# The delta rule's gates, key products, mask and turns of the next step, issued beside the main part of the present step

### What does this kernel compute?

```python
def gated_delta_rule(q, k, v, g, beta):
    ...
    gc = jnp.cumsum(g.astype(f32).reshape(bn, hn, nc, c), axis=-1)
    ...
    diff = gc[..., :, None] - gc[..., None, :]
    decay = jnp.where(incl, jnp.exp(jnp.where(incl, diff, 0.0)), 0.0)
    kb = k * beta[..., None]
    lower = jnp.where(strict, jnp.einsum('bhnid,bhnjd->bhnij', kb, k) * decay, 0.0)
    a_mat = jnp.eye(c, dtype=f32) + lower
    rhs = jnp.concatenate([v * beta[..., None], kb * jnp.exp(gc)[..., None]], axis=-1)
    sol = lax.linalg.triangular_solve(a_mat, rhs, left_side=True, lower=True, unit_diagonal=True)
    u, w = sol[..., :dv], sol[..., dv:]
    qk = jnp.einsum('bhnid,bhnjd->bhnij', q, k) * decay

    def step(state, inp):
        q_c, k_c, u_c, w_c, g_c, qk_c = inp
        v_new = u_c - jnp.einsum('bhck,bhkv->bhcv', w_c, state)
        o_c = (jnp.einsum('bhck,bhkv->bhcv', q_c * jnp.exp(g_c)[..., None], state)
               + jnp.einsum('bhij,bhjv->bhiv', qk_c, v_new))
        g_last = g_c[..., -1:]
        state = (state * jnp.exp(g_last)[..., None]
                 + jnp.einsum('bhck,bhcv->bhkv', k_c * jnp.exp(g_last - g_c)[..., None], v_new))
        return state, o_c
```

### Which lines change?

The first part of a step becomes units of its own (`first_tensor`, `first_vector`, `first_scalar`), with semaphores that both directions share. It is issued for step + 1 among the segments of the main part of step; that of step 0 is issued alone ahead. In the lists of an engine a round holds the main segments of both directions and then the first segments of both. The first part has one bank (bank 3 of its direction) in place of three, used by its products one after another. The buffers that live from one step into the next are doubled; room for it comes from slot 1 of the weight ring. So the loads of the first experts wait for the end of the delta rule and begin with expert 1. The semaphores for the weights of overflow blocks are fewer.

```diff
+FIRST_PE = (("decay",), (), ("qk",), (), ("kk",), (), ("QKT",), (), ("LT",), ())
+FIRST_DVE = (("bg",), ("decay",), (), ("QK",), (), ("strict", "L"), (), (), (), ())
+FIRST_ACT = ((), ("eg", "decay"), (), (), (), (), (), ("QKT",), (), ("LT",))
...
+        spare = [m.ring[1][:, i * 512:(i + 1) * 512] for i in range(8)] + [m.place(f"dn_spare{i}", 7168 + i * 512, 512) for i in range(2)]
+        self.twice = [{c: (self.buf[dr][c], spare[5 * dr + i]) for i, c in enumerate("bfg")} for dr in range(2)]
+        self.first_tmp = [spare[5 * dr + 3:5 * dr + 5] for dr in range(2)]
...
-    def both(unit, *args):
-
-        for step in range(TT):
-            running = [unit(*args, dr, step) for dr in range(2)]
+    def both(e, unit, first=None):
+
+        for step in range(-1, TT):
+            running = [unit(e, dr, step) for dr in range(2)] if step >= 0 else []
+            if first and step + 1 < TT:
+                running += [first(e, dr, step + 1) for dr in range(2)]
             while running:
                 running = [u for u in running if next(u, "done") != "done"]
...
+    def first_tensor(self, t, dr, step):
...
+        if step:
+            yield
+            yield
+        t.wait_ge(*V("bg"))
+        if step >= 2:
+            t.wait_ge(*self.dve(dr, step - 2, "o"))
+        t.do.matmul(bank, m.c("ones"), low, start=True, stop=True).then_inc(mine, 1)
+        yield
+        yield
+        for name, off in (("qk", 0), ("kk", 4)):
+            t.wait_ge(*A("eg"))
+            t.wait_ge(*V("QK" if off else "decay"))
+            for hd in range(4):
+                last = t.do.matmul(bank[:, hd * P:(hd + 1) * P], self.qkv[:, off + hd, cols], self.qkv[:, 4 + hd, cols], start=True, stop=True)
+            last.then_inc(mine, 1)
+            yield
+            yield
+        t.wait_ge(*V("L"))
+        self.turn(t, bank, g).then_inc(mine, 1)
+        yield
+        yield
+        t.wait_ge(*A("QKT"))
+        self.turn(t, bank, low).then_inc(mine, 1)
...
     def unit_tensor(self, t, dr, step):
...
-        t.wait_ge(*V("bg"))
-        t.do.matmul(B[0], m.c("ones"), b["a"], start=True, stop=True).then_inc(mine, 1)
-        yield
-        yield
-        if step:
-            t.wait_ge(*V("new1", step - 1))
-        for bank, off in ((B[1], 4), (B[2], 0)):
...
-        t.wait_ge(*V("L"))
-        self.turn(t, B[0], b["d"]).then_inc(mine, 1)
-        self.turn(t, B[1], b["e"]).then_inc(mine, 1)
-        yield
...
+    def first_vector(self, v, dr, step):
...
+        if step:
+            yield
+            yield
...
+        v.do.tensor_tensor(heads(low), over_heads(m.c(f"cum{dr}")), g_col.unsqueeze(2).to_broadcast([P, 4, P]), ALU.mult).then_inc(mine, 1)
+        yield
+        v.wait_ge(*A("eg"))
+        v.do.tensor_tensor(heads(decay), heads(bank), over_heads(m.c(f"bar{dr}")), ALU.add).then_inc(mine, 1)
+        yield
+        yield
+        v.wait_ge(*A("decay"))
+        v.wait_ge(*Q("qk"))
...
+        v.do.tensor_tensor(g, bank, decay, ALU.mult).then_inc(mine, 1)
+        yield
+        yield
+        v.wait_ge(*V("QK"))
+        for hd in range(4):
+            c = slice(hd * P, (hd + 1) * P)
+            last = v.do.scalar_tensor_tensor(out=decay[:, c], in0=decay[:, c], scalar=b_col[:, hd:hd + 1], in1=m.c(f"strict{dr}"),
+                                             op0=ALU.mult, op1=ALU.mult)
...
+        v.wait_ge(*Q("kk"))
+        v.do.tensor_tensor(low, bank, decay, ALU.mult).then_inc(mine, 1)
...
+    def first_scalar(self, a, dr, step):
...
+        if step:
+            yield
+            yield
+        yield
+        a.wait_ge(*Q("decay"))
...
+        a.do.activation(eg, bank, ACT.Exp).then_inc(mine, 1)
+        a.wait_ge(*self.dve_first(dr, step, "decay"))
+        for hd in range(4):
+            c = slice(hd * P, (hd + 1) * P)
+            last = a.do.activation(decay[:, c], decay[:, c], ACT.Exp, bias=self.cum[:, dr, i, hd:hd + 1], scale=-1.0)
...
+        for _ in range(6):
+            yield
+        a.wait_ge(*Q("QKT"))
+        a.do.activation(g, bank, ACT.Copy).then_inc(mine, 1)
+        yield
+        yield
+        a.wait_ge(*Q("LT"))
+        a.do.activation(f, bank, ACT.Copy).then_inc(mine, 1)
...
     def unit_pool(self, g, dr, step):
...
-        for _ in range(4):
-            yield
         if step:
             g.wait_ge(*Q("kd1", step - 1))
...
-    def sync(self, s):
-        m, S = self.m, self.m.sem
-        for e in range(3):
+    def sync(self, s, delta):
+        m, S = self.m, self.m.sem
+        for dr in range(2):
+            s.wait_ge(*delta.dve(dr, TT - 1, "o"))
+        for e in (1, 0, 2):
```

More of the change, by code:

```diff
@@ L215 @@
     "tok_turned", "tok_v", "tok_a", "states",
-    "dn_pe0", "dn_pe1", "dn_dve0", "dn_dve1", "dn_act0", "dn_act1", "dn_pool0", "dn_pool1",
+    "dn_pe0", "dn_pe1", "dn_dve0", "dn_dve1", "dn_act0", "dn_act1", "dn_pool0", "dn_pool1", "dn_pe_first", "dn_dve_first", "dn_act_first",
     "o_square", "o_reduced", "o_root", "o_normed",
@@ L1268, in marks, with first_mark @@
     return {name: i + 1 for i, name in enumerate(names)}
-UNIT_PE = marks("decay", "kk", "qk", "LT", "QKT", "sq0", "sqT0", "x0", "sq1", "sqT1", "x1", "sq2", "x2", "turn0", "w0",
-                "j0", "turn1", "w1", "j1", "U", "WT", "ws0", "o0", "kd0", "ws1", "o1", "kd1")
-UNIT_DVE = marks("bg", "decay", "QK", "strict", "L", "N", "NT", "X", "sq0", "x0", "sq1", "x1", "sq2", "x2", "j0", "j1", "WT",
+UNIT_PE = marks("sq0", "sqT0", "x0", "sq1", "sqT1", "x1", "sq2", "x2", "turn0", "w0", "j0", "turn1", "w1", "j1", "U", "WT",
+                "ws0", "o0", "kd0", "ws1", "o1", "kd1")
+UNIT_DVE = marks("N", "NT", "X", "sq0", "x0", "sq1", "x1", "sq2", "x2", "j0", "j1", "WT",
                  "new0", "fade0", "state0", "new1", "fade1", "state1", "o")
-UNIT_ACT = marks("eg", "decay", "LT", "QKT", "sqT0", "sqT1", "turn0", "w0", "turn1", "w1", "U")
+UNIT_ACT = marks("sqT0", "sqT1", "turn0", "w0", "turn1", "w1", "U")
 UNIT_POOL = marks("qe", "kd", "vb", "kb", "J0", "J1")
+FIRST_PE = (("decay",), (), ("qk",), (), ("kk",), (), ("QKT",), (), ("LT",), ())
+FIRST_DVE = (("bg",), ("decay",), (), ("QK",), (), ("strict", "L"), (), (), (), ())
+FIRST_ACT = ((), ("eg", "decay"), (), (), (), (), (), ("QKT",), (), ("LT",))
+def first_mark(table, dr, step, name):
+    per_unit = sum(len(names) for names in table)
+    at = 2 * per_unit * step
+    for names in table:
+        if name in names:
+            return at + dr * len(names) + names.index(name) + 1
+        at += 2 * len(names)
+    return None
 JOINS = ("join32", "join64")
@@ L1320, in pool, with pe_first, dve_first, act_first @@
         return self.m.sem[f"dn_pool{dr}"], step * len(UNIT_POOL) + UNIT_POOL[name]
+    def pe_first(self, dr, step, name):
+        return self.m.sem["dn_pe_first"], first_mark(FIRST_PE, dr, step, name)
+    def dve_first(self, dr, step, name):
+        return self.m.sem["dn_dve_first"], first_mark(FIRST_DVE, dr, step, name)
+    def act_first(self, dr, step, name):
+        return self.m.sem["dn_act_first"], first_mark(FIRST_ACT, dr, step, name)
     @staticmethod
@@ L1401, in tensor @@
         t.wait_ge(S["tok_a"], TT)
-        self.both(self.unit_tensor, t)
+        self.both(t, self.unit_tensor, self.first_tensor)
         for dr in range(2):
@@ L1448, in vector @@
         v.wait_ge(S["scales"], 2)
+        v.wait_ge(S["lo"], PIECE_OUT2)
         v.wait_ge(S["tok_turned"], 2 * TT)
         v.wait_ge(S["normed"], 16)
-        self.both(self.unit_vector, v)
+        self.both(v, self.unit_vector, self.first_vector)
         self.gated_rows(v)
@@ L1561, in scalar @@
             a.do.activation(self.v_tok[:, i, :], m.bank[2 * i + 1], ACT.Copy).then_inc(S["tok_a"], 1)
-        self.both(self.unit_scalar, a)
+        self.both(a, self.unit_scalar, self.first_scalar)
         for dr in range(2):
@@ L1595, in gpsimd @@
         g.wait_ge(S["normed"], 16)
-        self.both(self.unit_pool, g)
+        self.both(g, self.unit_pool)
     def per_head(self, t, bank, left, right):
@@ L1624, in turn @@
         return last
+    def first_tensor(self, t, dr, step):
+        m, bank = self.m, self.m.bank[4 * dr + 3]
+        mine = m.sem["dn_pe_first"]
+        i = self.tile(dr, step)
+        cols = slice(i * P, (i + 1) * P)
+        low, g = self.first_tmp[dr][0], self.twice[dr]["g"][step % 2]
+        V = lambda name: self.dve_first(dr, step, name)
+        A = lambda name: self.act_first(dr, step, name)
+        if step:
[23 more added lines that the diff above has]
+        yield
     def unit_tensor(self, t, dr, step):
@@ L1629, in unit_tensor @@
         mine = m.sem[f"dn_pe{dr}"]
-        i = self.tile(dr, step)
-        cols = slice(i * P, (i + 1) * P)
+        gT = self.twice[dr]["g"][step % 2]
         V = lambda name, s=step: self.dve(dr, s, name)
@@ L1635, in unit_tensor @@
         if step:
-            t.wait_ge(*V("state0", step - 1))
-        t.wait_ge(*V("bg"))
-        t.do.matmul(B[0], m.c("ones"), b["a"], start=True, stop=True).then_inc(mine, 1)
```

(117 more changed lines are left out.)

3 lines of the change are left out of this document (removed).

### Where does the old version spend its time?

How to read it: one execution, slowest core, us unless ns; L and a number is a source line. 1 busy time by engine, 2 the same in 40 slices (tenths; PEclk the granted TensorE clock), 3 DMA queues, 4 the chain that set the end, 5 groups by cost and what they waited for, 6 DMA issues and landing times.

```text
span 1953.4 us, 22515 instructions
## 1 busy us (share of the span) xinstructions
PE 1652.9 (85%) x9465; PEld 1143.2 (59%) x9465; DVE 875.5 (45%) x1298; ACT 559.3 (29%) x955; POOL 168.6 (9%) x156
## 2 busy tenths in 40 slices
PE   4979888999999978888886777758789999999982
PEld 3756555888888846556655556546445545555541
DVE  5652644554355337685767556652621111111112
ACT  2212643443244223374544223221211111111110
POOL 0005000110011003000003212200000000000000
PEclk8978789999999989999987788879799999999996
DMA  9363011213521418101200000004159999999985
GB/s 375 147 263 123 1 44 43 87 52 94 167 65 52 155 42 162 44 1 45 87 0 1 1 2 2 1 1 195 69 212 409 420 420 417 418 406 416 412 366 194
DMA packets 120153, 312.99 MB, mean 160 GB/s; under 512 B 25712, under 2 KB 73840, under 8 KB 92272
## 3 DMA queue, kind: packets, MB, share of 16 engines
q1 hardware_dynamic: 101424, 235.33, 32.6%
q10 hardware_dynamic: 14016, 71.96, 9.0%
q0 software_dynamic: 4608, 4.21, 0.6%
HBM read 305.17 MB, written 18.87 MB: 166 GB/s over the span
## 4 chain that ended last, share of the span: by engine, by line
PE 59%; DVE 17%; DMA 12%; ACT 7%; issue 4%; SPq 1%; ACTq 1%; POOL 0%; DVEq 0%; POOLq 0%
PE bank L146 9%; PE bank L147 9%; PE bank L148 9%; PE bank L2198 9%; DMA weight_ring<-w_up_dram 8%; PE bank L2147 3%; PE bank L2216 3%; DVE dn_conv L1462 2%; PE bank L425 2%; PE bank L1611 1%; DMA expert_up<-w_up_dram 1%; PE bank L796 1%; DVE w_lo L350 1%; PE bank L767 1%; DVE dn_c L1748 1%
## 5 line engine op out<-in xcount | busy, mean ns | idle before, releaser
L2198 PE MATMUL bank<-weight_ring,residual_T 128*64 128x512 f32 x768 | 230.1, 605 | 23.0 <-DMA weight_ring<-w_up_dram 15.2
L2198 PEld LDWEIGHTS bank<-weight_ring,residual_T 128*64 128x64 f32 x768 | 76.3, 139 | 149.7 <-issue 147.5
L2430 DVE TENSOR_TENSOR hidden<-hidden,bank 128x256 f32<-128x256 f32 x32 | 13.5, 421 | 300.5 <-ACT hidden L2493 300.5
L146 PE MATMUL bank<-mlp_hT_hi,w_mlp_hi 128*128 128x512 f32 x352 | 138.4, 393 | 9.7 <-DVE mlp_hT_lo L456 9.7
L350 DVE TENSOR_TENSOR w_mlp_lo<-weight_ring,w_mlp_hi 128x1024 fp32r<-128x1024 f32 (+1 forms) x60 | 79.8, 1332 | 133.5 <-ACT w_mlp_hi L343 133.5
L147 PE MATMUL bank<-mlp_hT_lo,w_mlp_hi 128*128 128x512 f32 x352 | 137.6, 391 | 0.0
L148 PE MATMUL bank<-mlp_hT_hi,w_mlp_lo 128*128 128x512 f32 x352 | 137.4, 390 | 0.0
L146 PE MATMUL bank<-hT_hi,w_hi 128*128 128x512 f32 (+2 forms) x272 | 117.1, 430 | 21.0 <-DVE hT_lo L454 8.4
L350 DVE TENSOR_TENSOR w_lo<-weight_ring,w_hi 128x1024 fp32r<-128x1024 f32 x60 | 75.9, 1274 | 110.0 <-ACT w_hi L343 110.0
L2216 PE MATMUL bank<-expert_down,hidden 128*64 128x512 f32 x512 | 116.0, 592 | 0.5 <-ACT hidden L2497 0.5
L2198 PE MATMUL bank<-expert_up,residual_T 128*64 128x512 f32 x256 | 113.3, 595 | 0.0
(11 more groups left out here) (415 smaller groups left out, 3281.5 us busy)
## 6 DMA issues: line engine op xcount, KB each, us to landing
expert_down<-w_down_dram ACTq DMA_DIRECT2D x64, 1024.0 KB, 12.9
weight_ring<-w_gate_dram SPq DMA_DIRECT2D x48, 1024.0 KB, 8.5
weight_ring<-w_up_dram SPq DMA_DIRECT2D x48, 1024.0 KB, 18.0
weight_ring<-mod_w_dram SPq DMA_DIRECT2D x12, 2048.0 KB, 10.8
weight_ring<-w_in_dram SPq DMA_DIRECT2D x11, 2048.0 KB, 8.9
weight_ring<-ffn_up_dram SPq DMA_DIRECT2D x20, 1024.0 KB, 7.7
expert_up<-w_gate_dram SPq DMA_DIRECT2D x16, 1024.0 KB, 17.3
expert_up<-w_up_dram SPq DMA_DIRECT2D x16, 1024.0 KB, 21.9
```

Source lines behind the costliest of these rows:

```text
L146: t.do.matmul(out, lhs[0], rhs[0], start=first, stop=False)
L2198: last = t.do.matmul(bank[half * CAP:(half + 1) * CAP, :], src[:, k, at:at + CAP], sides[half][:, k], start=k == 0, stop=k == DC - 1)
```

### How long did it take before?

| what | value |
|---|---|
| median of three runs | 1945.57 us (1943.18 to 1958.16) |
| the profiled execution's own time | 1955.35 us |
| its span in the profile | 1953.4 us |
| TensorE matmul (PE) busy | 1652.9 us, 85% |
| VectorE (DVE) busy | 875.5 us, 45% |
| ScalarE (ACT) busy | 559.3 us, 29% |
| GpSimd (POOL) busy | 168.6 us, 9% |
| granted TensorE clock, mean | 0.915 |

### Faster or slower?

Run time went up by 1.6%.

The changed kernel takes 1974.65 us (median of four runs, 1973.77 to 1979.80) beside 1951.87 us for the kernel before (1943.18 to 1958.80 in the same runs). The ratio is 1.0156, with a 95% interval from 1.0121 to 1.0191: slower by 1.2% to 1.9%. The medians differ by 22.8 us; beside 19 further runs of the kernel before (median 1946.81 us) it is 27.8 us. The profiled execution took 1974.31 us, its span is 1972.0 us.

The account below looks back on a forecast made before the run. The delta rule was taken as a chain hopping between VectorE, TensorE and ScalarE, no engine bounding it alone. Gaining 2.5 us a step, 7.5 for three, less 2.5 in step 0, netted 5 to 6: 1940 us, range 1922 to 1951.

Parts of the forecast that it names:

- the moved work: First-part segments placed among the main part's doublings and joins: their waits cost 12 us of 14.7 per step, gaining 2.5.
- What is taken away: First part of the delta rule, L1736 to L1760: 14.7 us leave the chain in three of four steps, 44 us.
- The wait for the second doubling: Second doubling's matmuls wait for L1736 and its matmuls: about 4 us per step, both directions.
- The chain of exponentials: ScalarE's exponentials run one direction after the other, with VectorE waiting inside the round: about 3.9 us per step.
- The query and key products: Masked query products and the key products behind them: about 1.3 us per step.
- Mask and L: Mask and L, twice (1.14 + 0.69), in a join that waits about half of that: about 2 us per step.
- The transposes: Transposes of the moved first part: about 1 us per step.
- Step 0: First step of the delta rule, its first part alone on one bank: loses about 2.5 us.
- The strongest way to slower: Shared semaphores and single bank stall the main part for 20 us a step rather than 12, making 1964 us.

### Why was the prediction wrong?

It forecast 1940 us, 5 to 6 us less than the 1945.57 us of the kernel before; the measured time was 1974.65 us beside 1951.87 us before, slower by 1.2% to 1.9%. **Main cause:** the moved first parts cost more beside the main parts than they had cost between the steps, because their segments wait inside each engine's fixed order and the main part's ready work stands behind them. With the same operations issued in rounds where their inputs are ready, the kernel took 1933.46 us, 41.2 us less; in the profiles 31.4 us of that lie between the first doubling's copies and the second join. The second cause is GpSimd: with its four products held back until VectorE's masked matrices N, NT and X are made, it took 1961.12 us, 13.5 us less. With both edits it took 1916.05 us. Two steps of the prediction failed. It priced the moved work at 12 us a step, and this cost 15.3 to 17.0 us, the excess mostly in the wait for the first join (put at 2 us, grown by 5.2). And it put GpSimd at nothing without a reason, which cost 4.2 us in each of three steps.

Point by point, by the second step of the changed kernel and the third of the kernel before where nothing else is said:

- **What is taken away: right.** The prediction said that 14.7 us of first part leave the chain in three steps, 44 us. The profile after has no such stretch, and 14.7 us are gone from each of three steps, 44.0 us.
- **Where the cost lies: right in kind.** It said that the moved segments stand in the doublings and that their waits hold up what is behind them. The wait for the second doubling was put at 4 us and grew by 4.4. The chain of exponentials was put at 3.9 and grew by 4.7. The query and key products were put at 1.3 and added 1.4.
- **The join: the step of the sum that was mis-sized.** Mask and L were put at 2 us; the stretch to the first join grew by 5.2 us. The mask was priced at 1.14 us for either direction, but beside GpSimd's join product the second took 3.23 us (the trace before already had one mask at 4.06 us beside GpSimd's products), and TensorE's queue had the transpose that needs it ahead of the join's matmuls. The transposes, put at 1 us, added 1.7 in the second join. In sum the moved work cost 17.0 us from the first doubling's copies to the second join, not 12, and 15.3 us in the third step, where the granted clock was higher (0.92, not 0.82). Issued where its inputs are ready, it cost 6.1 us.
- **The step that was missing: GpSimd was left out.** The prediction's sum has no term for GpSimd. Before, its four products for a direction started as soon as the decay was known, during the first part. Now the decay is known a step ahead, and the products start when the state's last matmul frees their buffers, and still run when VectorE makes N, NT and X. These six operations went from 3.86 to 8.07 us, 4.2 us in each of three steps, 12.7 us on the chain. With GpSimd held back they went back to 3.86 us with the operands in the same buffers. The last step, which has nothing moved beside it, shows this alone: 8.08 us to the first copies.
- **The clock was left out.** The second chunk took 10.6 to 11.1 us in all four steps after, and 7.6 us in two of four before, at granted clocks of 0.50 to 0.60 and 1.00. That is 7.7 us of the profiled difference, 1.5 us of them GpSimd's beside an operation on the state. Whether the change brings the lower clock about is open: with the moved work in later rounds the kernel was faster than before although three of its four second chunks took 10.5 to 11.1 us; in the kernel with GpSimd held back, the profiled execution had 1.00 there in three steps, and ten runs of that kernel fall into two groups, 1948 to 1951 and 1958 to 1963 us.
- **Step 0: right.** It was to lose 2.5 us on its one bank and lost 2.4: 0.2 us in its first part (13.8 to 14.0) and 2.2 us behind it, where NT waits for transposes that follow one another on that bank.
- **The other side.** The strongest way to slower was put at 20 us of stall a step, from shared semaphores and the single bank, which made 1964 us. The steps with moved work grew by 20.4 to 23.0 us, so the size was near. But with the single bank and the shared semaphores kept, the later rounds took most of it back: what stalled was the order of the segments. The last step, without moved work, grew by 7.8 us, which that sentence did not have.

So the delta rule gained 44.0 us and lost 49.1 (moved work in the doublings and joins), 12.7 (GpSimd beside N, NT and X), 8.1 (behind the joins, mostly the clock of the second chunks), 2.4 (step 0) and 0.6 us (last step): 28.9 us more in the profiles. The forecast had 36 and 2.5 us on the losing side.

On GpSimd and VectorE: the Trainium skill, page "SBUF — State Buffer", section "Who interferes with whom", says that a VectorE instruction with two inputs in SBUF contends with a GpSimd instruction that reads SBUF, and that one with at most one such input, outside certain fast modes, does not. The traces agree: N, NT and X and L1788, with both inputs in SBUF, went from 0.69 to between 1.07 and 1.75 us beside GpSimd, while before the change the addition of a constant to a bank (L1739, one input in SBUF) kept 0.69 us beside it.

### What carries over to other kernels?

When work is moved beside a chain to fill idle time, place each moved operation behind the round in which its input is made, so that the engine need not wait for it: here an engine that ran its list in order paid for a wait with everything that stood behind it. The same operations cost 15.3 to 17.0 us a step where they waited and about 6 us in the later rounds. And when inputs come earlier, look at what else they set off: here GpSimd's products slid from a harmless place onto the chain, and one wait on a later mark gave 13.5 us back.

### What did the runs show of the hardware that was not expected?

- Six VectorE operations of 128x512 with both inputs in SBUF took 3.86 us alone and 8.07 us beside GpSimd's products; GpSimd's were slower as well (L1968: 1.04 us in the run that held them back, 1.49 us beside VectorE). Four masks of 128x128 took 1.14 us alone and 3.23 us beside GpSimd's join product (4.06 us beside its products in the kernel before). VectorE's copies from a bank (L1842) took 0.42 us each throughout.
- TensorE's granted clock in the second chunk of a step was 0.99 to 1.00 in some steps and 0.50 to 0.69 in others, and the same program showed both. In the changed kernel's second step it was 1.00 from 1162.0 to 1172.4 us, with TensorE busy 9.0 of 10.4 us; in the stretch to 1177.1, busy 3.0 of 4.7 us, it was 0.85; in the second chunk it was 0.60. In the kernel with GpSimd held back, the same two stretches had TensorE busy 8.7 of 10.0 us and then 2.4 of 4.1 us, and the clock stayed at 1.00. What decides between them was not settled.
